# Weight loads issued for two 512 KB units at a time, with the staging slots released in pairs

## The diff under test

The load function now keeps every even unit back and issues when the odd one comes. If the two lie one below the other in the same columns of the weight, they are one transfer of 1 MB into two neighbouring slots; if they lie side by side (the output projections, in most places), they are two transfers of 512 KB, issued one behind the other. Both wait until VectorE has finished both units that lay in the two slots. One semaphore now counts the landings of a pair of slots, and ScalarE waits for the count of the whole pair before it splits either unit.

```diff
--- before.py
+++ after.py
@@ -264,7 +264,7 @@
         def semaphore(name):
             return ctx.enter_context(nc.semaphore(name))
 
-        landed = [semaphore(f"landed{s}") for s in range(RAWS)]
+        landed = [semaphore(f"landed{s}") for s in range(RAWS // 2)]
         hi_done = semaphore("hi_done")
         lo_done = semaphore("lo_done")
         w_used = semaphore("w_used")
@@ -415,19 +415,40 @@
         block = ctx.enter_context(nc.Block())
 
 
+        landed_count = []
+
         @block.sync
         def _(sp):
-            st = {"u": 0}
+            st = {"u": 0, "first": None}
 
             def load(src, rows, cols, ncol):
 
                 u = st["u"]
                 st["u"] += 1
+                if u % 2 == 0:
+                    st["first"] = src, rows, cols, ncol
+                    return
+                nk = UW // ncol
+                assert st["first"][3] == ncol
+                _, rows0, cols0, _ = st["first"]
                 if u >= RAWS:
                     sp.wait_ge(lo_done, u - RAWS + 1)
-                nk = UW // ncol
                 v = src.rearrange("(k p) n -> p k n", p=P)
-                sp.dma_start(view(raw, u % RAWS, ncol), v[:, rows:rows + nk, cols:cols + ncol]).then_inc(landed[u % RAWS], 16)
+                at = (u - 1) % RAWS
+                if cols == cols0:
+                    assert rows == rows0 + nk
+                    dst = raw[:, at:at + 2, :].rearrange("p s n -> p (s n)").rearrange("p (k n) -> p k n", n=ncol)
+                    part = v[:, rows0:rows0 + 2 * nk, cols:cols + ncol]
+                else:
+                    assert rows == rows0 and cols == cols0 + ncol
+                    for n, col in enumerate((cols0, cols)):
+                        sp.dma_start(view(raw, at + n, ncol), v[:, rows:rows + nk, col:col + ncol]).then_inc(landed[at // 2], 16)
+                    st[at] = st.get(at, 0) + 32
+                    landed_count.append(st[at])
+                    return
+                sp.dma_start(dst, part).then_inc(landed[at // 2], 16)
+                st[at] = st.get(at, 0) + 16
+                landed_count.append(st[at])
 
             def ffn(l, i, win, wout):
                 for col in (0, FF):
@@ -554,7 +575,7 @@
                     if u >= UNITS:
                         return
                     st["u"] += 1
-                    act.wait_ge(landed[u % RAWS], 16 * (u // RAWS + 1))
+                    act.wait_ge(landed[u % RAWS // 2], landed_count[u // 2])
                     if u >= RING:
                         act.wait_ge(w_used, u - RING + 1)
                     act.activation(wh[:, u % RING, :], raw[:, u % RAWS, :], ACT.Copy,
```

## What the kernel has to compute

```python
def _swiglu(x, w_in, w_out):
    gate, up = jnp.split(x @ w_in, 2, axis=-1)
    return (jax.nn.silu(gate) * up) @ w_out

for i in range(DEPTH):                       # DEPTH 4, D_MODEL 1024, D_FF 2816, SEQ 256
    kind, j = i % N_MIXERS, i // N_MIXERS
    x = _layernorm(a * x + 0.5 * _swiglu(x, ffn1_w_in[i], ffn1_w_out[i]), ln_g[i, 0], ln_b[i, 0])
    if kind == 0:
        mix = _sb_mixer(x, sb_w_in[j], sb_w_out[j])
    elif kind == 1:
        mix = _swa_mixer(x, swa_w_in[j], swa_sinks[j], swa_w_out[j], cos, sin)
    else:
        mix = _dilated_mixer(x, dil_w_in[j], dil_w_out[j], cos, sin)
    x = _layernorm(a * x + mix, ln_g[i, 1], ln_b[i, 1])
    x = _layernorm(a * x + 0.5 * _swiglu(x, ffn2_w_in[i], ffn2_w_out[i]), ln_g[i, 2], ln_b[i, 2])
    x = x + jax.nn.sigmoid(x @ ple_w_gate[i]) * (p[i] @ ple_w_proj[i])
```

## The kernel as it stood

| what | before |
|---|---|
| time, median of 3 (lowest to highest) | 2207.43 us (2206.21 to 2209.37) |
| profiled execution: time, its span | 2210.43 us, 2208.6 us |
| TensorE busy | 2187.2 us, 99% of the span |
| VectorE busy, ScalarE busy | 1508.3 us (68%), 1063.7 us (48%) |
| chain of waits: share of TensorE | 93% |
| all waits of TensorE for a `wl` unit | 0.5 us, 2 times |
| all waits of ScalarE for a transfer into `raw` | 99.4 us, 99 times |
| transfer of one unit, issue to landing, lowest / median / highest | 3.4 / 4.6 / 10.1 us |
| HBM read over the span | 398.53 MB, 181 GB/s |
| granted TensorE clock | 0.999 |

### Its profile

The page is one execution under the profiler, slowest core; times in us unless marked ns, Lnnn a source line. Parts: engine busy times, 40 slices in busy tenths (PEclk is TensorE's granted clock), DMA queues, the critical chain, the costliest instruction groups (busy, mean ns, idle before and its releaser), DMA issues.

```text
span 2208.6 us, 28811 instructions
## 1 busy us (share of the span) xinstructions
PE 2187.2 (99%) x11834; PEld 1846.2 (84%) x11834; DVE 1508.3 (68%) x1735; ACT 1063.7 (48%) x1311; POOL 19.4 (1%) x61
## 2 busy tenths in 40 slices
PE   8999999999999999999999999999999999999999
PEld 7888878887888788888888888778887888888887
DVE  5667776666666876667667766766666666776666
ACT  5445554445444654445444454454435444555443
POOL 0000000000000000000000000000000000000000
PEclk9999999999999999999999999999999999999999
DMA  8664547565665366546664545546655665546563
GB/s 272 192 202 154 185 127 224 185 201 163 211 192 178 106 207 203 190 152 221 201 194 154 179 137 169 184 136 208 192 194 174 207 197 166 172 153 210 179 199 105
DMA packets 286964, 401.48 MB, mean 182 GB/s; under 512 B 12400, under 2 KB 178416, under 8 KB 286704
## 3 DMA queue, kind: packets, MB, share of 16 engines
q1 hardware_dynamic: 286832, 399.63, 56.5%
HBM read 398.53 MB, written 1.05 MB: 181 GB/s over the span
## 4 chain that ended last, share of the span: by engine, by line
PE 93%; DVE 4%; ACT 1%; DMA 1%; issue 1%; POOL 0%; ACTq 0%; DVEq 0%; POOLq 0%
PE ps L1325 26%; PE ps L1220 16%; PE ps L1222 16%; PE ps L1221 16%; PE ps L1330 14%; PE ps L1263 3%; DVE wl L848 1%; PE ps L1465 0%; ACT wh L560 0%; DMA raw<-in_ffn_w_in 0%; PE ps L1576 0%; PE ps L1484 0%; PE ps L1568 0%; DMA raw<-in_sb_w_out 0%; DVE htl L1133 0%
## 5 line engine op out<-in xcount | busy, mean ns | idle before, releaser
L848 DVE TENSOR_TENSOR wl<-raw,wh 128x1024 fp32r<-128x1024 f32 x714 | 848.3, 1221 | 323.8 <-ACT wh L560 320.8
L560 ACT ACTIVATE wh<-raw 128x1024 fp32r<-128x1024 f32 x730 | 734.7, 1051 | 158.4 <-PE ps L1222 55.7
L1325 PE MATMUL ps<-xhl,wh 128*128 128x512 f32 x2560 | 623.0, 391 | 0.0
L1325 PEld LDWEIGHTS ps<-xhl,wh 128*128 128x128 f32 x2560 | 470.6, 188 | 91.5 <-issue 0.3
L1330 PEld LDWEIGHTS ps<-xhl,wl 128*128 128x128 f32 x2560 | 329.6, 192 | 12.7
L1220 PE MATMUL ps<-wh,xhl 128*128 128x512 f32 (+1 forms) x848 | 334.5, 394 | 4.2 <-DVE xhl L855 2.5
L1330 PE MATMUL ps<-xhl,wl 128*128 128x256 f32 x2560 | 335.3, 283 | 0.0
L1222 PE MATMUL ps<-wh,xhl 128*128 128x512 f32 (+1 forms) x848 | 328.9, 388 | 0.0
L1221 PE MATMUL ps<-wl,xhl 128*128 128x512 f32 (+1 forms) x848 | 328.6, 388 | 0.0
L1220 PE MATMUL ps<-wh,hth 128*128 128x512 f32 x800 | 313.1, 391 | 0.0
L1222 PE MATMUL ps<-wh,htl 128*128 128x512 f32 x800 | 311.3, 389 | 0.0
(11 more groups left out here) (117 smaller groups left out, 1177.2 us busy)
## 6 DMA issues: line engine op xcount, KB each, us to landing
raw<-in_ffn_w_in SPq DMA_DIRECT2D x352, 512.0 KB, 4.7
raw<-in_ffn_w_out SPq DMA_DIRECT2D x176, 512.0 KB, 4.6
raw<-in_dil_w_in SPq DMA_DIRECT2D x72, 512.0 KB, 4.5
raw<-in_sb_w_in SPq DMA_DIRECT2D x48, 512.0 KB, 4.6
raw<-in_ple_w_gate SPq DMA_DIRECT2D x32, 512.0 KB, 4.5
raw<-in_sb_w_out SPq DMA_DIRECT2D x16, 512.0 KB, 4.8
gb<-in_ln_g SPq DMA_DIRECT2D x12, 512.0 KB, 6.1
gb<-in_ln_b SPq DMA_DIRECT2D x12, 512.0 KB, 6.8
```

The lines of the kernel that those rows point to most:

```text
L560: act.activation(wh[:, u % RING, :], raw[:, u % RAWS, :], ACT.Copy, scale=HD ** -0.5 if u in scaled else 1.0).then_inc(hi_done, 1)
L848: ins = dve.tensor_tensor(wl[:, u % RING, :], raw[:, u % RAWS, :], wh[:, u % RING, :].bitcast(F32), ALU.subtract)
L1325: return pe.matmul(ps[:, bank + c, :], view(wh, u % RING, SUB)[:, k, c * P:(c + 1) * P], xhl[:, 4 * half + k].rearrange("p r t m -> p (r t ...
```

## Timing with the edit

New time over old: 1.0167, so slower.

| what | before | after |
|---|---|---|
| time, median of 3 (lowest to highest) | 2207.43 us (2206.21 to 2209.37) | 2243.74 us (2243.05 to 2248.57) |
| ratio, 95% interval | | 1.0167 [1.0153, 1.018] |
| profiled execution: time, its span | 2210.43 us, 2208.6 us | 2248.57 us, 2246.7 us |
| TensorE busy, same 11834 matmuls | 2187.2 us | 2196.2 us |
| chain of waits: shares of TensorE, VectorE, DMA | 93%, 4%, 1% | 78%, 9%, 7% |

The kernel is 36.3 us (1.7%) slower. The profiled execution after is the longest of its three, 4.8 us above the median. All lines of the kernel after from the load function on stand 21 further down: L560 is now L581 (high split), L848 L869 (low split), L1263 L1284 (transposes), L886 L907 (hidden values of block 0).

What follows compares the result with a forecast made beforehand. The prediction took TensorE to set the time. It added 1.4 us at the start and 0.7 us in attention to 2207.4 us, giving 2209.5 us, with a range of 2205.5 to 2221 us.

Steps and rivals of the forecast that it cites:

- Almost nothing to give back.: Whole span: TensorE waits only 0.5 us for split weights, so earlier or cheaper transfers could gain almost nothing.
- The turn of a pair of slots: Steady FFN: landing about 5.0 us plus three splits gives 8.5 us, within the 11.05 us each slot pair has.
- Eight ring slots cover short delays. So the FFN should stay as it is.: FFN stages: split weights waiting in eight ring slots absorb short delays, so no time is lost there.
- The start, +1.4 us: Program start: first split moves from 6.95 to about 8.4 us, first matmul with weights from 9.4 to 10.8.
- forecast of +2.1 us: Whole kernel: the loss expected from the start and from small waits in attention, on top of 2207.4 us.
- 0.7 us for small waits in attention: Attention: splits that wait for a pair hold up the softmax work behind them, adding 0.7 us.
- The strongest way to the slower side: FFN: pairs landing in 8 us or more empty the ring, about 0.45 us over 9 x 8 periods, near 2240 us.

## Review

### Why the prediction was wrong

The main cause of the loss is one dependency, met once in each of the eight FFN stages. At the opening of a stage, in its fixed order, VectorE has to make the low part of weight unit 12 (the first of the down projection, which TensorE uses only later) before it makes the hidden values (gate times up) that TensorE transposes next. With slots released and landings awaited in pairs, this unit came so late that the hidden values started 3.6 us later than before, set against TensorE, at the opening that was read (second FFN of layer 1). That opening had 1.3 us of slack, and TensorE idled 2.35 us. Over the eight openings the wait grew from 3.2 us, all at the first, to 23.1 us. With only VectorE's order changed, so that the hidden values come ahead of unit 12, and every load left in pairs, the kernel took 2216.67 us instead of 2243.74: 27 of the 36.3 us hang on that order, the lower clock that followed the waits included (TensorE busy 2196.2 us with the change, 2188.7 us with the order changed, 2187.2 us before). The other 9 us are in part the start of the program (1.1 us) and small waits in attention and between stages; they were not taken apart further.

- **"Almost nothing to give back."** Right. TensorE was the bound, and nothing became faster. The DMA queue's share fell from 56.5% to 53.6%, and no time came of it. With each pair as two transfers of 512 KB the kernel took 2244.28 us, so joining them into 1 MB was worth nothing; the queue's share was 53.5% there too, so its fall didn't come from the size either. The Trainium skill, in "DMA: Bandwidth & Descriptors", section "Bandwidth", advises to batch transfers to at least 1 MiB for 75% of peak or more, from measurements of transfers issued by GpSimd (here SyncE issues them). No run here shows a gain from that size: this kernel moves 179 GB/s with TensorE busy 98% of the span, and is not bound by its transfers.
- **The turn of a pair of slots, 5.0 us of landing and 8.5 us in all, against 11.05 us that the steady FFN period allows.** Right: 5.1 us in the median, and 1052.50 - 1043.76 = 8.74 us from one issue to the next issue into the same slots at the opening. The FFN period stayed at 16.57 us, as predicted.
- **"Eight ring slots cover short delays. So the FFN should stay as it is."** This is the step that failed: the prediction put the loss in the FFN at nothing, because split weights lie ready for TensorE in eight ring slots. The ring covers what TensorE reads from the ring. It does not cover other work that stands behind a split in VectorE's order. And I compared the turn with the mean supply needed over a period (11.05 us per turn), not with the opening of a stage, where units 8 to 13 are wanted in a burst. There two turns stand one behind the other: load of 8/9, both splits, load of 12/13. Before, each unit's load went out when its own slot came free, and unit 12 was split from 1032.02 us on, with its low part done at 1034.33, just ahead of the hidden values at 1034.60.
- **Which half of the pairing.** With the slots released in pairs and each unit awaited alone, the kernel took 2213.76 us (+6); with single release and both landings awaited, 2234.9 us (+27); with both, +36. At the opening read the hidden values come 1.1 us, 2.6 us and 3.6 us late: the delays add, and the first 1.3 us is free. So 6 us for the release is its price alone; on top of the common landing it costs 9.
- **The start, +1.4 us, because the first unit has to wait for the second to land.** The mechanism was right: the first high split moved from 6.95 to 8.04 us, and the first matmul with weights from 9.40 to 10.50 us, +1.1 us. Alone, this and the 0.7 us below made up the whole forecast of +2.1 us.
- **0.7 us for small waits in attention and between stages.** Too small: with the first 14 units of every FFN stage loaded singly, openings and start included, pairs elsewhere still cost 6 us. One such place is a transpose of `x` that waits for VectorE (2.6 us in 2 waits after the change, 0.4 us in 1 before). How the 6 us divide over the places was not measured.
- **The strongest way to the slower side, about 2240 us.** The time was nearly met, the mechanism was not: it wanted landings of 8 us or more and rings that run empty in all 72 periods. Landings took 5.1 us in the median, and the periods lost nothing. That the time came near is luck, and its sum has a slip: 0.45 us is lost per turn, in which the two slot pairs take 4 units, and a period has 6, so it would be 0.68 us per period and about 2256 us.

The clock's part is read from windows of 10 us. At the first FFN opening, where TensorE idled 6.7 us, it was granted half clock, 1.2 GHz, from 40 to 50 us, and did 5.76 us of matmuls in that time; four later windows have a mean of 0.83, three of them after openings with waits of 2.2 to 2.6 us and one after a wait of 2.2 us in attention. After the other four openings, with waits of 2.1 to 2.4 us, the clock stayed full. The Trainium skill, in "TensorE: Matmul & The Clock Gate", section "Part 1: The HAM clock gate (the "warmup" mystery)", says that the clock depends on how busy the array has recently been; the trace agrees. With only VectorE's order changed, no such window up to 2200 us was under full clock but those of the first opening (0.96 and 0.87, as before the change). How the 9.0 us of longer busy time divide over the single waits was not measured, and the profiled execution had more of it than the other two (mean clock 0.994 against 0.998 and 0.997).

### What to carry to other kernels

When staging slots are coupled, don't compare the turn of a slot with the mean demand of the steady loop alone: look at the openings of stages, where several units are wanted in a burst, and count how many turns stand in a row. Then ask what other work stands behind the late unit on the engines that run in a fixed order, and how much slack that work has, since at the opening read here a delay cost nothing up to the slack and in full above it, and a lower clock can follow the wait. Here, waiting for the second half before using the first was the dear part of the joint transfer (27 us alone, against 6 us for the joint release), and as the loads were not the bound, joining them gave nothing back.

### What the runs showed of the hardware

Two transfers of 512 KB issued one behind the other completed together as fast as one of 1 MB: 5.2 and 5.3 us from the first issue, at one opening. In the median a transfer of 512 KB took 4.6 us before the change and one of 1 MB 5.1 us after it, so the second 512 KB added 0.5 us.

Waits of nearly the same length had different effects on the clock in one execution: after 2.23 us at an opening (matmuls again at 1525.03 us) a window mean of 0.83, after 2.40 us at another (354.70 us) full clock.
